# Stick-breaking attention and router of a decoder trunk: another order of TensorE's products, a second bank for the value outputs, and more stand-in products

### What is the reference?

```python
def stick_breaking_attention(q, k, v):          # blocks of 128 queries
    z = jnp.einsum('bqhd,bshd->bhqs', qb, kb) * scale
    causal = s_idx < t_idx
    log_1m_beta = jnp.where(causal, jax.nn.log_sigmoid(-z), 0.0)
    suffix = lax.cumsum(log_1m_beta, axis=3, reverse=True) - log_1m_beta
    attn = jnp.where(causal, jnp.exp(jax.nn.log_sigmoid(z) + suffix), 0.0)
    outs.append(jnp.einsum('bhqs,bshd->bqhd', attn.astype(vb.dtype), vb))

def moe_swiglu(h, w_router, w_gu, w_down):
    logits = (h @ w_router).astype(jnp.float32)
    top_val, top_idx = lax.top_k(logits, TOP_K)
    top_w = jax.nn.softmax(top_val, axis=-1)
    gates = jnp.sum(jax.nn.one_hot(top_idx, N_EXPERTS) * top_w[..., None], axis=1)
    for e in range(N_EXPERTS):
        y = y + gates[:, e:e + 1] * swiglu(h, w_gu[e], w_down[e])
```

### Which lines change?

The value outputs of pairs 2 and 4 go to bank 1, where before they went to bank 0 with the others. Bank 1 holds the query products of number 3 before that, so the values of pair 2 wait for the eighth count of `kq_copied`; those of pairs 3 and 4 wait for an earlier count of `o_copied` than before. In round 2 the suffix sums of pair 1 stand ahead of the values of pair 0. In the router three runs of stand-in products are two longer: 8 become 10, 3 become 5, and 2 stand newly between the two halves of the first gathering.

```diff
-VALUE_BANK = [0, 0, 0, 0, 0, 2, 4, 6]
+VALUE_BANK = [0, 0, 1, 0, 1, 2, 4, 6]
...
             def weighted_values(c):
 
                 pe.wait_ge(p_done, c + 1)
-                if c == 0:
-                    pe.wait_ge(kq_copied, 7)
+                if c in (0, 2):
+                    pe.wait_ge(kq_copied, 7 + c // 2)
                 elif c <= 4:
-                    pe.wait_ge(o_copied, c)
+                    pe.wait_ge(o_copied, (c + 1) // 2 if c < 4 else 3)
...
             for r in range(1, KT + 2):
-                if r >= 2:
+                if r > 2:
                     weighted_values(r - 2)
                 if r <= KT:
                     suffix_sums(r - 1)
+                if r == 2:
+                    weighted_values(0)
                 if r == 1:
                     queries(2, (1,))
...
             logits_of(1)
-            keep_warm_r(8)
+            keep_warm_r(10)
 
             pe.wait_ge(sel_done, 1)
...
-            keep_warm_r(3)
+            keep_warm_r(5)
...
             pe.wait_ge(oneh_done, 1)
             gather_first(0)
+            keep_warm_r(2)
             pe.wait_ge(tbl_done, 1)
             final_item = pe.value_load(table_i[0:1, 4:5], min_val=NE - 1, max_val=MAX_ITEMS - 1)
             gather_first(1)
```

### What does the profiler show before the change?

How to read it: one execution, slowest core, us unless ns; L and a number is a source line. 1 busy time by engine, 2 the same in 40 slices (tenths; PEclk the granted TensorE clock), 3 DMA queues, 4 the chain that set the end, 5 groups by cost and what they waited for, 6 DMA issues and landing times.

```text
span 1190.6 us, 18832 instructions
## 1 busy us (share of the span) xinstructions
PE 1173.5 (99%) x5898; PEld 990.3 (83%) x5898; DVE 964.8 (81%) x1083; ACT 834.3 (70%) x946; POOL 67.7 (6%) x110
## 2 busy tenths in 40 slices
PE   8999999999998999999999999999999999999997
PEld 8998888887897888888888888888888888888885
DVE  5876655556656679899999999999999999989996
ACT  6445544445656578788788788888878878878885
POOL 1000000000000051000000001001001001000000
PEclk9999999999999989999999999999999999999999
DMA  8672756567440499999999999999999999999980
GB/s 250 200 259 88 231 188 199 176 219 275 152 167 1 138 400 394 388 378 386 389 383 372 389 384 366 389 393 360 389 393 360 393 388 362 394 386 357 395 299 36
DMA packets 185688, 359.18 MB, mean 302 GB/s; under 512 B 12020, under 2 KB 71476, under 8 KB 185652
## 3 DMA queue, kind: packets, MB, share of 16 engines
q1 hardware_dynamic: 182832, 348.99, 80.9%
q0 software_dynamic: 2016, 7.34, 2.3%
q10 hardware_dynamic: 804, 2.39, 0.5%
HBM read 351.86 MB, written 6.82 MB: 301 GB/s over the span
## 4 chain that ended last, share of the span: by engine, by line
PE 97%; DVE 1%; ACT 1%; DMA 1%; issue 0%; ACTq 0%; DVEq 0%; SPq 0%
PE ps L1313 30%; PE ps L1315 30%; PE ps L1314 30%; PE ps L1419 1%; PE ps L1607 1%; PE ps L1390 1%; PE ps L1425 1%; DMA x<-in_x 1%; PE ps L1728 1%; PE ps L1624 0%; PE ps L1710 0%; PE ps L1590 0%; PE ps L1684 0%; PE ps L1597 0%; PE ps L1432 0%
## 5 line engine op out<-in xcount | busy, mean ns | idle before, releaser
L850 DVE TENSOR_TENSOR wlo<-raw,whi 128x1024 fp32r<-128x1024 f32 x658 | 785.2, 1223 | 149.8 <-ACT whi L529 130.8
L529 ACT ACTIVATE whi<-raw 128x1024 fp32r<-128x1024 f32 x657 | 686.6, 1059 | 235.2 <-PE ps L1315 233.4
L1313 PE MATMUL ps<-whi,hT_hi 128*128 128x512 f32 x912 | 361.9, 397 | 0.4 <-DVE hT_lo L882 0.4
L1315 PE MATMUL ps<-whi,hT_lo 128*128 128x512 f32 x912 | 356.4, 391 | 0.0
L1314 PE MATMUL ps<-wlo,hT_hi 128*128 128x512 f32 x912 | 355.9, 390 | 0.0
L1315 PEld LDWEIGHTS ps<-whi,hT_lo 128*128 128x128 f32 x912 | 171.6, 188 | 36.7
L1313 PEld LDWEIGHTS ps<-whi,hT_hi 128*128 128x128 f32 x912 | 171.9, 189 | 34.6 <-DVE hT_lo L882 0.8
L1314 PEld LDWEIGHTS ps<-wlo,hT_hi 128*128 128x128 f32 x912 | 172.1, 189 | 34.1
L1313 PE MATMUL ps<-whi,actT_hi 128*128 128x512 f32 x440 | 172.2, 391 | 0.0
L1315 PE MATMUL ps<-whi,actT_lo 128*128 128x512 f32 x440 | 171.5, 390 | 0.0
L1314 PE MATMUL ps<-wlo,actT_hi 128*128 128x512 f32 x440 | 171.3, 389 | 0.0
(11 more groups left out here) (234 smaller groups left out, 829.9 us busy)
## 6 DMA issues: line engine op xcount, KB each, us to landing
raw<-in_moe_w_gu SPq DMA_DIRECT2D x352, 512.0 KB, 7.8
raw<-in_moe_w_down SPq DMA_DIRECT2D x176, 512.0 KB, 7.9
raw<-in_ffn_w_gu SPq DMA_DIRECT2D x44, 512.0 KB, 4.7
raw<-in_a_w_in SPq DMA_DIRECT2D x24, 512.0 KB, 4.5
raw<-in_ffn_w_down SPq DMA_DIRECT2D x22, 512.0 KB, 3.9
raw<-in_w_kv SPq DMA_DIRECT2D x16, 512.0 KB, 9.1
raw<-in_a_w_out SPq DMA_DIRECT2D x8, 512.0 KB, 9.0
raw<-in_b_w_q SPq DMA_DIRECT2D x8, 512.0 KB, 4.5
```

Of the source, the lines that this page charges most:

```text
L529: act.activation(whi[:, ring(at)], slot(s)[:, h * HALF:(h + 1) * HALF], ACT.Copy).then_inc(hi_done, 1)
L850: dve.tensor_tensor(wlo[:, ring(at)], slot(s)[:, h * HALF:(h + 1) * HALF], whi[:, ring(at)], ALU.subtract).then_inc(lo_done, 1)
L1313: pe.matmul(to, left[0], right[0], start=first, stop=False, skip_group_check=True)
L1315: return pe.matmul(to, left[1], right[0], start=False, stop=last, skip_group_check=True)
```

### How fast was the old version?

| | before |
|---|---|
| median of 3 runs | 1191.74 us (1191.62 to 1191.8) |
| the profiled execution | 1192.38 us, its span 1190.6 us |
| mean granted TensorE clock | 0.994 |
| TensorE busy | 1173.5 us (99%) |
| VectorE busy | 964.8 us (81%) |
| ScalarE busy | 834.3 us (70%) |
| chain that ended last | TensorE 97% |

### Faster or slower?

New time over old: 1.0020, so close to no change.

| | before | after |
|---|---|---|
| median | 1192.06 us (1191.62 to 1192.64, 10 runs) | 1194.57 us (1193.82 to 1195.76, 10 runs) |
| ratio, 95% interval | | 1.0020 [1.0012, 1.0029] |
| the profiled execution | 1192.38 us, span 1190.6 us | 1193.82 us, span 1192.1 us |
| mean granted TensorE clock | 0.994 | 0.996 |

The change makes the kernel 2.5 us slower, 0.2%. The profiled execution after is the fastest of its ten, so the two traces lie only 1.4 us apart. Of that, 0.5 us arise before anything that the change touches: the attention starts at 347.75 us of the span before and at 348.26 us after. Only the other 1.0 us can be read in the traces as an effect of the change.

What follows compares the result with a forecast made beforehand. The prediction took TensorE to bound everything behind the attention without idle time. Its terms, 1.4 + 1.6 + 0.2 - 1.8 = 1.4 us lost, gave 1193.1 us, range 1189.2 to 1197.0 us.

Steps and rivals of the forecast that it cites:

- A stall of 3.1 us at pair 2: Attention: TensorE stalls about 3.1 us before the values of pair 2, which need the last query columns; pair 2 2.2 us later.
- The gain of 0.9 us from the new order: Attention, round 2: suffix sums of pair 1 no longer stand behind a 0.88 us wait; following rounds start about 0.9 us earlier.
- A net 1.4 us lost by the late round: Attention: removed copy waits take part of the delay back, but pair 5's scores and softplus are late; net 1.4 us lost.
- A fall of the clock behind the stall, 3.2 us at even odds: Attention: the stall may bring the clock down, about 3.2 us lost at even odds, counted as 1.6 us.
- The router keeps the clock, 3.0 us back: Router: of 3.4 us lost to the lower clock about 3.0 can come back, at a chance of 0.6, counted as 1.8 us.
- the likelier case of the forecast: Router: the longer runs of stand-in products hold the clock, given a chance of 0.6.
- Gains and losses reach the end one for one, as TensorE has no idle time behind the attention: Behind the attention: TensorE bounds everything without idle time, so attention and router gains or losses arrive in full.
- 1.8 - 0.2 = 1.6 us: Router: 1.8 us average gain from the held clock, less some 0.2 us that the stand-in products cost beyond filling waits.
- the bound of 0.2%: Whole kernel: limit for counting as same; forecast 0.1% slower, chances 0.17 faster, 0.48 same, 0.35 slower.

Runs made afterwards that it cites:

- the attention's part alone: The changed kernel with the router's three runs of stand-in products as before (8, 3 and none); 1196.87 us, ratio 1.0030.

### Why was the prediction right in its direction, and which of its steps missed?

**The main cause.** The change loses time because the values of pair 2, moved to bank 1, have to wait for the query products that lie in that bank to be scaled out. VectorE does that only behind the softplus of pair 4, and TensorE stood idle for 3.13 us. With the value outputs put back in one bank, and all else as changed, the kernel took 1190.37 us instead of 1194.57 us, and less than the 1192.06 us of the kernel before. The idle time costs in two ways, which the length of the attention shows. With one bank the attention took 50.65 us. With the second bank and stand-in products that fill the wait it took 52.82 us: the lateness costs 2.2 us. As changed it took 54.45 us: the clock costs 1.6 us more, for behind the idle time TensorE ran at its lower level, 1.2 GHz, and the round behind it took 4.9 us instead of 3.5. With the wait filled the whole kernel took 1192.24 us, 2.3 us less than as changed. Against this loss of 3.8 us stand two gains: 1.1 us from the suffix sums placed ahead of the first values (the attention before took 51.78 us), and 1.7 us from the router's stand-in products. They don't make up for it, and 1.0 us is left in the traces.

**A stall of 3.1 us at pair 2.** The forecast read it from two rows before: TensorE ready at 374.8 us, the query columns done at 377.9 us, both 0.9 us earlier with the new order. The trace after has 3.13 us. This step was right, and it is the step that tells the direction. The gain of 0.9 us from the new order was about right too: 1.1 us.

**A net 1.4 us lost by the late round.** The course of it was right, the size somewhat too large: 1.0 us, measured with the clock held up. The values of pair 2 came 2.0 us later than before. The removed waits of 1.22 and 1.06 us for the copies brought that down to 0.2 us at pair 4, and the softplus, late as forecast, brought it up again to 1.0 us at the end of the attention.

**A fall of the clock behind the stall, 3.2 us at even odds.** The fall came in both traces in which TensorE stood idle through the stall, and not in the one where stand-in products fill it. Its price was 1.6 us in one trace and 2.8 us in the other. Two terms of this step missed and made up for each other: the odds were too low and the price too high. That the 1.6 us counted are the 1.6 us measured in the changed kernel is luck; in the other trace they fall 1.2 us short. The Trainium skill, in "TensorE: Matmul & The Clock Gate", section "Part 1: The HAM clock gate (the "warmup" mystery)", says that the throttled state is the default and that activity releases it, and that the phase in which a kernel meets the clock gate varies from run to run. The two lengths of the low stretch, 1.7 and 3.4 us of full clock lost behind the same idle time of 3.13 us, agree with that.

**The router keeps the clock, 3.0 us back.** It did keep it in all five traces with the longer stand-in products, and in none of the three without them. This was the likelier case of the forecast, counted at 0.6. The size was right as well: with these products TensorE reached the first expert item's first transposes 3.1 us earlier, the stand-in products' own cost taken off.

**Gains and losses reach the end one for one, as TensorE has no idle time behind the attention.** This step failed. With the router's stand-in products alone, TensorE reached the transposes of the first expert item's first pair of chunks 3.1 us earlier, measured from the start of the attention, and those of the second pair only 1.7 us earlier. TensorE showed no wait there in the kernel before, because VectorE's result, the low part of the activations, was made 1.3 us ahead of its use. That slack, and the 0.7 us by which the low part itself came earlier, were nearly all that TensorE could gain; then it waited 1.1 us. VectorE's side of the first item goes through a wait for GpSimd's table of items, and the table too came only 0.7 us earlier. Moving VectorE's wait for the table one quarter of a pair later removed TensorE's wait of 1.1 us, put one of 0.47 us in its place, and brought 0.6 us in the trace. A loss in the attention, on the other hand, arrived in full: with the attention's part alone, 3.8 us in the attention were 3.8 us at the end, and VectorE's step behind the table came 47.8 us after it, against 48.0 us before.

**The sum.** The forecast was 1.4 us lost, 1193.1 us; the traces of before and after give 2.7 - 1.7 = 1.0 us behind the start of the attention, and the medians 2.5 us. It comes near the traces in part by luck. For the router it counted 1.8 - 0.2 = 1.6 us, as 3.0 us at a chance of 0.6; the clock did hold, and the gain was cut to 1.7 us by VectorE, which the forecast did not have. The median ended at the bound of 0.2% that the forecast set between "same" and "slower".

**What stays open.** The 1.5 us between the traces' 1.0 us and the medians' 2.5 us add up, to rounding, from three parts: 0.5 us ahead of the attention, 0.3 us by which the profiled execution before lay above its median, and 0.75 us by which the one after lay under its median. What makes the other executions of the changed kernel longer than the profiled one was not traced. A longer low stretch of the clock would fit its three slowest runs, 1194.97 to 1195.76 us, whose mean granted clock was 0.994 against 0.996 in the profiled one, but not the four from 1194.38 to 1194.76 us, whose clock was 0.997. With the attention's part alone the profiled run, with the long low stretch, is in the slower group at a clock of 0.992, while the two faster runs had 0.993 and 0.997. Why four of six runs fell there is open too. And of the 1.7 us that the router's stand-in products gain in the traces, the medians show 0.4 us when they are the only change; 0.9 us of the rest lies ahead of the attention, in code that is the same, and whether that is chance was not tried.

### What carries over to other kernels?

A second PSUM bank removes the wait for the copy only if nothing else still lives in it: find the last reader of what stands there and where that reader comes in its engine's order, and compare that time with the start of the new writer. Where an idle time on TensorE can't be avoided and the clock falls behind it, products that nobody reads can bring back a good part of what the wait costs: 13 of them brought back 2.3 us here, of the 4.2 us that the second bank cost. And before a gain on one engine is passed on to the end, take the slack of the results that the other engines hand it a few microseconds later: the gain is capped by it and by what those engines gain themselves, here at 1.7 us of 3.1, while the attention's loss came through whole.

### What did the runs show of the hardware?

- An idle time of 3.13 us on TensorE was followed in both traces by its lower clock level, 1.2 GHz, granted clock 0.50 in the windows that lie wholly in it. How long it stayed differed by a factor of two between them, 1.7 and 3.4 us of full clock lost, at the same idle time.
- In the router the lower level came with no idle time over 0.8 us, behind gathering products of 128 columns and small ones of 8 columns; two more stand-in products at each of three places kept the full level in all five traces that have them. Which of the three places matters was not tried.
- Two more stand-in products of 512 columns in front of the products on the router's selection delayed these by 0.04 us (23.31 us instead of 23.27 us behind the last copy of a value output). They took 0.24 us each (ten 2.56 us, eight 2.09 us), and TensorE had idled 0.27 us there for VectorE.
